# Head pair scores placed under the last query tiles, and the norms of two latents folded into later scales

**Profile.** The page is one execution under the profiler, slowest core; times in us unless marked ns, Lnnn a source line. Parts: engine busy times, 40 slices in busy tenths (PEclk is TensorE's granted clock), DMA queues, the critical chain, the costliest instruction groups (busy, mean ns, idle before and its releaser), DMA issues.

```text
span 3003.2 us, 49963 instructions
## 1 busy us (share of the span) xinstructions
PE 2911.6 (97%) x17072; PEld 2539.8 (85%) x17072; DVE 2100.2 (70%) x3250; ACT 1370.0 (46%) x1786; POOL 177.0 (6%) x81
## 2 busy tenths in 40 slices
PE   6998999999999999979999999999999999999999
PEld 5877888888888888867788888888888888888888
DVE  4975768876886786567776777777757666775674
ACT  3324756644554455324443445454445533443434
POOL 3865000000000000000000000000000000000000
PEclk9999999999999999889999999999999999999998
DMA  9655355665656655524455655555545655556554
GB/s 227 178 137 125 87 140 175 189 189 183 188 183 191 188 182 165 142 86 137 141 152 183 178 171 168 167 175 175 186 151 190 195 189 189 189 182 196 182 181 127
DMA packets 596730, 507.35 MB, mean 169 GB/s; under 512 B 90123, under 2 KB 594715, under 8 KB 596251
## 3 DMA queue, kind: packets, MB, share of 16 engines
q1 hardware_dynamic: 595040, 503.61, 56.1%
q0 software_dynamic: 560, 2.12, 0.2%
q10 hardware_dynamic: 1035, 0.40, 0.1%
HBM read 503.88 MB, written 2.12 MB: 168 GB/s over the span
## 4 chain that ended last, share of the span: by engine, by line
PE 90%; DVE 7%; ACT 2%; issue 1%; DMA 0%; POOL 0%; DVEq 0%; SPq 0%; ACTq 0%
PE banks L1531 55%; PE banks L1532 28%; PE banks L1586 2%; PE banks L1507 2%; DVE arena L870 2%; DVE w_lo L854 1%; DVE banks L1048 1%; ACT hp_f L653 1%; PE banks L1605 1%; PE banks L1840 0%; DMA cst<-tables 0%; PE banks L1887 0%; DVE hp_f L1169 0%; PE banks L1725 0%; PE banks L1843 0%
## 5 line engine op out<-in xcount | busy, mean ns | idle before, releaser
L1531 PE MATMUL banks<-hp,w_hi 128*128 128x512 f32 x4416 | 1574.2, 400 | 27.0 <-issue 10.0
L529 ACT ACTIVATE w_hi<-w_raw 128x1024 fp32r<-128x1024 f32 (+2 forms) x960 | 996.7, 1045 | 1199.4 <-PE banks L1532 1171.8
L854 DVE TENSOR_TENSOR w_lo<-w_raw,w_hi 128x1024 fp32r<-128x1024 f32 (+2 forms) x889 | 1061.6, 1205 | 574.5 <-ACT w_hi L529 556.2
L1532 PE MATMUL banks<-hp,w_lo 128*128 128x256 f32 x4416 | 1242.2, 281 | 0.0
L1531 PEld LDWEIGHTS banks<-hp,w_hi 128*128 128x128 f32 x4416 | 835.4, 189 | 230.0 <-issue 18.4
L1531 PE MATMUL banks<-yp,w_hi 128*128 128x512 f32 x2752 | 967.5, 396 | 3.9 <-DVE yp L1269 2.6
L1532 PEld LDWEIGHTS banks<-hp,w_lo 128*128 128x128 f32 x4416 | 840.3, 190 | 2.4 <-issue 1.9
L1532 PE MATMUL banks<-yp,w_lo 128*128 128x256 f32 x2752 | 772.5, 281 | 0.0
L1531 PEld LDWEIGHTS banks<-yp,w_hi 128*128 128x128 f32 x2752 | 518.4, 188 | 124.9 <-DVE yp L1269 3.6
L1532 PEld LDWEIGHTS banks<-yp,w_lo 128*128 128x128 f32 x2752 | 522.3, 190 | 0.1
L870 DVE TENSOR_REDUCE arena<-banks 128x256 f32<-128x512 f32 (+1 forms) x392 | 251.3, 683 | 104.9 <-PE banks L1532 104.6
(11 more groups left out here) (226 smaller groups left out, 1568.0 us busy)
## 6 DMA issues: line engine op xcount, KB each, us to landing
w_raw<-in_w_in SPq DMA_DIRECT2D x480, 256.0 KB, 3.1
w_raw<-in_w_up SPq DMA_DIRECT2D x352, 256.0 KB, 3.0
w_raw<-in_w_ffn_up SPq DMA_DIRECT2D x176, 256.0 KB, 3.7
w_raw<-in_w_ffn_gate SPq DMA_DIRECT2D x176, 256.0 KB, 3.0
w_raw<-in_w_down SPq DMA_DIRECT2D x160, 256.0 KB, 3.0
w_raw<-in_w_ffn_down SPq DMA_DIRECT2D x160, 256.0 KB, 3.0
w_raw<-in_w_out SPq DMA_DIRECT2D x128, 256.0 KB, 3.2
w_raw<-in_w_mla_proj SPq DMA_DIRECT2D x64, 256.0 KB, 3.0
```

What stands on the lines that cost most here:

```text
L529: nc.scalar.activation(w_hi[:, s, 0:n], w_raw[:, s, 0:n], ACT.Copy).then_inc(hi_ready, 1)
L854: v.tensor_tensor(w_lo[:, s, 0:n], w_raw[:, s, 0:n], w_hi[:, s, 0:n].bitcast(f32), ALU.subtract)\
L1531: mm(banks[:, b, :], w_hi[:, s, at:at + P], rhs[:, kt, :], start=kt == kt_first, stop=False)
L1532: ins = mm(banks[:, b, 0:T], w_lo[:, s, at:at + P], rhs[:, kt, 0:T], start=False, stop=kt == kt_last)
```

**Old kernel.**

- time, median of 3 runs (lowest to highest): 3004.32 us (3001.78 to 3010.94)
- profiled execution: its time, its span: 3005.02 us, 3003.2 us
- PE busy: 2911.6 us (97%)
- DVE busy: 2100.2 us (70%)
- ACT busy: 1370.0 us (46%)
- POOL busy: 177.0 us (6%)
- chain that ended last: PE 90%, DVE 7%, ACT 2%, issue 1%

**Reference program.**

```python
# first block, 16 query heads of 64, in three branches (compressed, selected, window)
s_win = jnp.einsum('bhqgd,bshd->bhqgs', qs, kw).astype(jnp.float32)
p_win = masked_softmax(s_win + bias_w.astype(jnp.float32), valid_w)
...
return gc[..., 0:1] * o_cmp + gc[..., 1:2] * o_sel + gc[..., 2:3] * o_win
...
x = x + jnp.concatenate([attn, conv], axis=-1) @ w_out[l]

def rmsnorm(x, g):
    xf = x.astype(jnp.float32)
    y = xf * lax.rsqrt(jnp.mean(xf * xf, axis=-1, keepdims=True) + EPS)
    return (y * g.astype(jnp.float32)).astype(x.dtype)

# second block: c_q is (256, 768), c_kv (256, 512), k_pe (256, 64); 16 heads, 128 + 64 wide
q = (rmsnorm(c_q, q_norm_g) @ w_uq).reshape(b, s, MLA_HEADS, MLA_QK)
q_nope = q[..., :MLA_NOPE]
q_rope = apply_rope(q[..., MLA_NOPE:], cos, sin)
kv = (rmsnorm(c_kv, kv_norm_g) @ w_ukv).reshape(b, s, MLA_HEADS, MLA_NOPE + MLA_V)
k_nope, v = kv[..., :MLA_NOPE], kv[..., MLA_NOPE:]
k_rope = apply_rope(k_pe[:, :, None, :], cos, sin)[:, :, 0, :]
...
sc = (q_nope . k_nope + q_rope . k_rope) * scale      # per head
sc = jnp.where(chunk_allowed(q_pos, k_pos)[None, None], sc, NEG_INF_2)
p = jax.nn.softmax(sc, axis=-1).astype(v.dtype)
return jnp.einsum('bhqk,bkhd->bqhd', p, v)
```

**Patch.** Two places. In the first block, the first head pair's scores are put on TensorE between the third and the fourth group of query tiles; its softmax runs on VectorE and ScalarE around the fourth group, its exponentials have two buffers of their own (`S[3]`, `S[4]`), the banks of the heads are numbered anew (`NSA_BANK`), and ScalarE rounds the last query weights ahead of the conv branch's sigmoid. The closing split of the conv branch ("mixed") is awaited by TensorE behind the turns of the first pair and the scores of the second. In the second block, the latents are split into high and low parts with the gain alone, pair by pair as they are evicted; the inverse roots, now one column per 128 positions, are formed from products with one column and are multiplied in later: into the keys (`r_kv`), into the turned values, and for the queries into the scale and bias of the exponentials (`neg_rq`). `latent_last` no longer waits for the banks of `latent` to be emptied by their last eviction, and one more weight unit of each next step is split in the step before.

```diff
+NSA_BANK = (4, 6, 2)
...
+        S += [yp_f[:, CT * T + 800 * a:CT * T + 800 * (a + 1)] for a in range(2)]
...
+        lat_units = [("latent", i, j) for i in range(2) for j in range(8)] + [("latent_last", 0, j) for j in range(4)] \
+            + [("kpe", 0, j) for j in range(2)] + [("mla", 0, j) for j in range(5)]
+        lat_n, lat_var, lat_root, lat_r = (small[:, 64 + 4 * j:68 + 4 * j] for j in range(4))
+        neg_rq = small[:, 80:82]
...
@@ scalar engine @@
             his("q", 0, 8, 12)
             root(ROOT["conv"], nv_conv)
-            his("q", 0, 12, 14)
+            his("q", 0, 12, 16)
             act.wait_ge(sem("conv_affine"), 1)
             nc.scalar.activation(conv_sq, conv_y, ACT.Sigmoid).then_inc(sem("conv_sigmoid"), 1)
-            his("q", 0, 14, 16)
-            act.wait_ge(sem("conv_gated"), 1)
-            nc.scalar.activation(yp[:, CT:KT, 0:T], conv_y, ACT.Copy).then_inc(sem("conv_hi"), 1)
-            his("w_out_conv", 0, 0, 4)
...
             exps(0)
             exps(1)
+            his("w_out_conv", 0, 0, 1)
+            act.wait_ge(sem("conv_gated"), 1)
+            nc.scalar.activation(yp[:, CT:KT, 0:T], conv_y, ACT.Copy).then_inc(sem("conv_hi"), 1)
+            his("w_out_conv", 0, 1, 4)
             for n in range(NQ // 2):
                 turned(2 * n)
-                next_hi(2 * n)
                 if n:
+                    next_hi(2 * n)
                     y_hi(n - 1)
                 turned(2 * n + 1)
                 if n < NQ // 2 - 1:
                     exps(2 * n + 2)
                     exps(2 * n + 3)
+                if n == 0:
+                    next_hi(0)
                 next_hi(2 * n + 1)
...
-            stream("latent")
-            first("kpe")
-
-            for k, (a, b) in enumerate(((0, QT), (QT, QT + KVT))):
-                act.wait_ge(sem("latent_scaled"), b // 2)
-                nc.scalar.activation(latsq[:, a:b, :], lat[:, a:b, :], ACT.Square).then_inc(sem("latent_squares"), 1)
-                root(ROOT["latent"] + k)
+            def lat_pair(p):
+
+                act.wait_ge(sem("latent_out"), p + 1)
+                nc.scalar.activation(latsq[:, 2 * p:2 * p + 2, :], lat[:, 2 * p:2 * p + 2, :], ACT.Square).then_inc(sem("latent_squares"), 1)
+                for t in range(2 * p, 2 * p + 2):
+                    ins = nc.scalar.activation(latp[:, t, 0:T], lat[:, t, :], ACT.Copy, scale=lat_g(t))
+                ins.then_inc(sem("latent_hi"), 1)
+
+            for m in range(4, 26):
+                if m % 4 == 0 and m >= 8:
+                    lat_pair(m // 4 - 2)
+                hi(*lat_units[m])
+            act.wait_ge(sem("variance"), ROOT["latent"])
+            nc.scalar.activation(lat_root, lat_var, ACT.Sqrt).then_inc(sem("rooted"), 1)
             act.wait_ge(sem("lambda_sums"), 1)
             nc.scalar.activation(small[:, 4:6], small[:, 2:4], ACT.Exp).then_inc(sem("lambda_exp"), 1)
-            first("mla")
+            hi(*lat_units[26])
...
-                                                   bias=small[:, 16 + 2 * a + b:17 + 2 * a + b], scale=scale,
+                                                   bias=small[:, 16 + 2 * a + b:17 + 2 * a + b],
+                                                   scale=neg_rq[:, b:b + 1] if scale is None else scale,
                                                    accum_out=small[:, 24 + 2 * a + b:25 + 2 * a + b])
                     ins.then_inc(sem(name + "_exp"), 1)
 
             def mla(i, last):
                 ph, nxt = ("mla_proj", 0) if last else ("mla", i + 1)
-                his("mla", i, 4, 8)
-                soft2("mla", MSCALE, i)
+                his("mla", i, 5, 8)
+                soft2("mla", None, i)
                 his(ph, nxt, 0, 3)
                 gate_sigmoid("mla", i, 0, merged)
-                his(ph, nxt, 3, 4)
+                his(ph, nxt, 3, 4 if last else 5)
...
@@ vector engine @@
             for g in range(4):
+                if g == 2:
+                    scores(0)
+                    scores(1)
                 used("q", 0, 4 * g + 4)
                 for c in range(2):
                     take(qT[:, 2 * g + c, :], g % 2 * 2 + c)
...
                 if g == 2:
                     dve.wait_ge(sem("conv_sigmoid"), 1)
                     v.tensor_tensor(conv_y, conv_y, conv_sq, ALU.mult).then_inc(sem("conv_gated"), 1)
+                    weighted(0)
+                    weighted(1)
+                if g == 3:
+                    lows("w_out_conv", 0, 0, 1)
                     dve.wait_ge(sem("conv_hi"), 1)
                     v.tensor_tensor(yp[:, CT:KT, T:], conv_y, yp[:, CT:KT, 0:T].bitcast(f32), ALU.subtract).then_inc(sem("mixed"), 1)
...
-            def latent_out(c0):
-                def run(i):
-                    for c in range(2):
-                        take(lat[:, i * 4 + c0 + c, :], c0 + c)
-                    scaled(lat[:, i * 4 + c0:i * 4 + c0 + 2, :], i * 4 + (C0["latent"] + c0 + 2 + LEAD)).then_inc(sem("latent_scaled"), 1)
-                return run
-
-            def normed_x(i):
-                for t in range(8 * i, 8 * i + 8):
-                    v.scalar_tensor_tensor(x[:, t, :], x[:, t, :], vcol("final_norm_g", t), r_x, ALU.mult, ALU.mult)
-
-            stream("latent", latent_out(0), latent_out(2), normed_x, low=2)
-            used("latent_last", 0, 4)
-            for c in range(2):
-                take(lat[:, 8 + c, :], c)
-            scaled(lat[:, 8:10, :], C0["latent_last"] + 2 + LEAD).then_inc(sem("latent_scaled"), 1)
-            first("kpe")
...
+
+            def lat_low(p):
+
+                dve.wait_ge(sem("latent_hi"), p + 1)
+                for t in range(2 * p, 2 * p + 2):
+                    ins = v.scalar_tensor_tensor(latp[:, t, T:], lat[:, t, :], lat_g(t), latp[:, t, 0:T].bitcast(f32), ALU.mult, ALU.subtract)
+                ins.then_inc(sem("latent_lo"), 1)
+
+            lo(*lat_units[6])
+            for p in range(5):
+                used(*lat_units[4 * p][:2], lat_units[4 * p + 3][2] + 1)
+                for c in range(2):
+                    take(lat[:, 2 * p + c, :], 2 * (p % 2) + c)
+                at.wait_for(chunk_out, C0["latent"] + 2 * p + 2 + LEAD)
+                v.memset(small[:, 6:7], 0.0).then_inc(sem("latent_out"), 1)
+                lo(*lat_units[4 * p + 7])
+                lat_low(p)
+                if p < 4:
+                    for t in range(4 * p, 4 * p + 4):
+                        v.scalar_tensor_tensor(x[:, t, :], x[:, t, :], vcol("final_norm_g", t), r_x, ALU.mult, ALU.mult)
+                    for m in range(4 * p + 8, 4 * p + 11):
+                        lo(*lat_units[m])
+            dve.wait_ge(sem("lambda_mm"), 1)
+            v.tensor_copy(small[:, 2:4], banks[:, 6, T:T + 2]).then_inc(sem("lambda_sums"), 1)
             used("kpe", 0, 2)
-            take(kraw, 2)
+            take(kraw, 3)
             at.wait_for(chunk_out, C0["kpe"] + 1 + LEAD)
             v.tensor_tensor(kraw, kraw, r_row, ALU.mult).then_inc(sem("kpe_scaled"), 1)
+            dve.wait_ge(sem("latent_sum"), 1)
+            link(v.tensor_tensor(lat_var, banks[:, 4, 0:4], lat_n, ALU.mult))
+            v.tensor_scalar(lat_var, lat_var, EPS, None, ALU.add).then_inc(sem("variance"), 1)
+            link(tiny_refine(ROOT["latent"], lat_var, lat_root, lat_r))
+            for k in range(2):
+                ins = v.tensor_tensor(lat_r[:, 2 * k:2 * k + 2], lat_r[:, 2 * k:2 * k + 2], tiny(6), ALU.mult)
+            link(ins)
+            v.tensor_scalar(neg_rq, lat_r[:, 0:2], -1.0, None, ALU.mult)
+            for b in range(QB):
+                ins = v.tensor_scalar(nv[:, 0, b * P:(b + 1) * P], ident, lat_r[:, 2 + b:3 + b], None, ALU.mult)
+            ins.then_inc(sem("latent_diagonal"), 1)
...
+            for m in range(24, 26):
+                lo(*lat_units[m])
...
             dve.wait_ge(sem("kpe_turned"), 1)
             link(rope(kpe, kraw, banks[:, 6, 0:T]))
-            for k, (name, a, b, n) in enumerate((("q_norm_g_2", 0, QT, RQ), ("kv_norm_g_2", QT, QT + KVT, RKV))):
-                dve.wait_ge(sem("latent_sum"), k + 1)
-                root_of(banks[:, 4 + k, 0:T], n, ROOT["latent"] + k)
-                for t in range(a, b):
-                    ins = v.scalar_tensor_tensor(lat[:, t, :], lat[:, t, :], vcol(name, t - a), nv[:, 2, :], ALU.mult, ALU.mult)
-                link(ins)
-                link(v.tensor_copy(latp[:, a:b, 0:T], lat[:, a:b, :]))
-                v.tensor_tensor(latp[:, a:b, T:], lat[:, a:b, :], latp[:, a:b, 0:T].bitcast(f32), ALU.subtract)\
-                    .then_inc(sem("latent_pair"), 1)
-
-            dve.wait_ge(sem("lambda_mm"), 1)
-            v.tensor_copy(small[:, 2:4], banks[:, 7, 0:2]).then_inc(sem("lambda_sums"), 1)
+            dve.wait_ge(sem("latent_row"), 1)
+            link(v.tensor_copy(r_kv, banks[:, 5, 0:T]))
...
-            first("mla")
+            lo(*lat_units[26])
...
                 take(qraw, 2)
```

(153 more changed lines are left out.)

51 lines of the change are left out of this document (5 added, 46 removed).

**Effect.** The edit saved 1.4% of the run time.

| | before | after |
|---|---|---|
| time, median (lowest to highest), 4 runs each | 3003.05 us (2996.21 to 3010.94) | 2962.18 us (2957.51 to 2965.69) |
| ratio, 95% interval | | 0.9862 (0.9833 to 0.9891) |
| profiled execution: its time, its span | 3005.02 us, 3003.2 us | 2957.51 us, 2955.7 us |

The change gains 40.9 us, 1.4%. The profiled execution after is the fastest of its four, so the two spans stand 47.5 us apart.

A forecast was written before the change was run, and what follows sets the result against it. TensorE, busy for 97% of the span, was taken to bound the kernel, so closing its idle time and slow clock counts. The terms summed as 17 + 8 + 8 + 5 = 38 us, likeliest time 2966 us, range 2950 to 2985.

The forecast's parts named there:

- Ahead of the query products: Gap between latent weights' sums and the latent attention's query products: of 24.4 us, 5 to 9 stay, 17 us gained.
- the twelve passes of the old sum: Sums ahead of the latent attention: twelve passes took 2.59 us at the low clock, 0.22 us each.
- The waits of 3.7 and 3.2 us ahead of the last latent tiles: Waits for an eviction and the next weights' low part go, with about 2 us of slow clock: 8 us.
- In the first block: TensorE's waits for the first pair's softmax (9.0 us) and GpSimd's low part (2.8): 8 us gained of 11.8.
- In the latent steps: Eight steps, two VectorE waits of about 0.6 and 0.5 us each; key scaling added, 5 us gained in all.
- The strongest way to a slower kernel: Scalings on TensorE's path cost 32 us, roots bring back most of the gap: near 3015 us; slower by over 0.3%: 0.02.
- The first half of it: Added scalings stand on TensorE's path in each latent step and cost 4 us a step, 32 us.
- The second half: Roots, now awaited ahead of the keys, bring back most of the gap ahead of the latent attention.

**Why the time came out where it did.**

The main cause of the 40.9 us is that the idle time of TensorE ahead of the latent attention has been closed. Before, 24.4 us lay between the last product of the latent weights and the first query product, from 1294.98 to 1319.35 us, and TensorE was busy for only 6.4 of them, while VectorE formed two rows of inverse roots, scaled ten tiles of latents by them, rounded them and split them. Now the low and high parts are formed from the latents with the gain alone while they are evicted, and the query products start at 1278.10 us, right behind 5.44 us of sums. The stretch from the root of the second block's first norm to the first latent scores fell from 114.2 to 90.6 us, 23.7 of the 39.5 us that the touched stretches gain.

These 23.7 us are order and norm together. A kernel before in which only the order of the weight preparation and of one copy was changed fell to 107.5 us, which is 6.7 us by order. It kept two waits ahead of the sums, 3.7 us for an eviction and 3.2 us for the low part of weights, that the change closes by banks and order too, though no run closes them alone. About 10 us are left for the norm off the latents' way. That is what remains of the sum and not a measurement by itself, and traces with the same code in this stretch differ by 2 to 3 us. With the low halves of the latents formed behind the roots again TensorE waited 4.8 us and the stretch was 1.7 to 4.3 us longer, so the early split of the low halves is a small part of it. How the rest divides between narrow roots and scalings that were folded away was not tried.

The second cause is the place of the weight splits in the latent steps: seven steps gained 9.5 us, and with the low parts of the gate weights back in their old place they took 220.9 us against 205.7 with the change and 215.25 before. The first block's part shortened its stretch by 6.3 us.

The prediction, point by point:

- Ahead of the query products 17 us were to be gained, 24.4 less 5 to 9 us of sums. Between the last latent product and the first query product it is 5.7 us now, so 18.7 were gained. The step was right, and the sums are near the lower end: 40 passes took 5.44 us, 0.14 us each. One reading under it was wrong: the twelve passes of the old sum, 0.22 us each, were taken to be at the low clock, but the granted clock was 1.00 from 1292 to 1298 us. The new passes start every 0.11 us at that level and every 0.21 us at the lower one.
- The waits of 3.7 and 3.2 us ahead of the last latent tiles were to go, with 2 us of slow clock; these items make 8.9 us, counted as 8. Both waits went. The slow clock did not quite: the end of the sums and the first query products still run at the lower of the two levels, 1.2 GHz (0.50 from 1276 to 1282 us), where the kernel before spent 20 us at it. A new wait of 1.5 us for an eviction stands ahead of the second half of the first key and value products. 25 us were counted for the whole stretch, 23.7 measured.
- In the first block 8 us of 11.8 were to be gained; it was 6.3. The direction was right, the releaser of what is left was not the one named: not VectorE's weighting and split, but ScalarE, which copies the turned exponentials only behind the conv branch's rounding and three weight units. TensorE waits 6.0 us for it. With this part alone in the old kernel the stretch took 137.2 us against 143.6, and the time was 2993.90 us against 3005.76; with everything but this part it was 2961.17 us against 3003.73, no longer than with it, so the medians do not resolve its 6.3 us.
- In the latent steps 5 us were to be gained in eight; seven steps gained 9.5. This is the term that was mis-sized. The prediction had the two waits of 0.6 and 0.5 us a step, 8.8 us in eight, and gave back almost half for the added key scaling. Nothing came back: two weight splits (2.35 us together) no longer stand ahead of the rotated queries, one of them drawn into the step before and one put behind the queries, and the key scaling puts only 0.69 us there. TensorE's idle time fell from 1.2 to 0.13 us a step. Its busy time fell too, from 29.56 to 29.31 us, and why was not looked into. With the low parts back in their old place the step took 31.58 us, against 29.44 with the change and 30.77 before.
- The strongest way to a slower kernel was that the scalings stand on TensorE's path in every step, at 4 us a step, and the roots bring the gap back. The first half of it came out much smaller: with the low parts in their old place a step is 0.8 us longer than before, of which 0.55 us is the wait behind the cosine product drawn ahead and 0.23 us the wait behind the key scaling. The second half did not happen, for the roots of both norms take 2.3 us from the sums and are formed under the query products.

The sum was 38 us. The touched stretches measure 39.5, the medians 40.9. The forecast of 2966 us against 2962.18 is in part luck: 25 for 23.7 and 8 for 6.3 are too much, 5 for 9.5 too little, and these misses stand on opposite sides.

Why the roots became cheap can be read from single instructions. VectorE's product of two tiles of 128x256 took 0.43 us, that of 128x4 0.16 us, and the reciprocal 1.75 us on a row of 256 and 0.18 us on the four columns. The Trainium skill, page "VectorE: DVE Perf Modes", section "The TRN2 errata — SBUF-src ops pay a fixed extra latency per instruction", states (N+151)/0.96 ns for a float32 `tensor_tensor` add of N elements. As an estimate for a product that is 424 ns at 256 elements and 161 ns at 4, and the trace agrees with 0.43 and 0.16 us.

**What to carry to other kernels.**

A norm that only scales positions need not stand ahead of a product: its inverse root is one factor for all channels of a position, so it can as well be multiplied in behind the product. As columns of positions both roots took 2.3 us here, where as a row the reciprocal alone takes 1.75 us and each tile costs one more pass. Fold it where the operand is evicted anyway, and then look at the order again, because the scaling lands on another path: with the weight splits in their old place every step here was 0.8 us longer than before, and 2.1 us longer than in the good order. Before an order is blamed on the releaser that the profile names, list all that the waiting engine waits for and when each was ready; with the last one taken away alone the old kernel ended at 3009.47 us against 3003.73.

**What the runs showed of the hardware that I had not expected.**

The same loop of products in the first feed-forward's up projections, with a granted clock of 1.00 and no wait of TensorE, ran at 22.19 us a step in some executions and at 22.61 in others, 1.9% apart. It changed from one loop to the next inside one execution (22.19, 22.61, 22.19 in the kernel before) and stayed constant inside a loop. A step holds 64 pairs of products, one of 512 and one of 256 columns, so a pair starts every 0.347 or every 0.353 us. In eight traces the first feed-forward took 760.0 to 769.6 us by this and by the clock in its last products (91.0 us at a granted clock of 0.91 to 95.0 us at 0.86), more than the first block's part of the change is worth. What sets the pace is open. It means that single profiled executions have to be compared stretch by stretch, and that a difference of 6 us in 3000 is seen in its stretch long before it is seen in the total.
